# Top-k over 136 candidate sums, decoded for four heads at a time, with the dot products and the last gate stores spread differently over the slabs

## The edit

The top-k of the 16 x 16 sums is done on 136 of them: the 16 best keys of the first half with the 8 best of the second, and the best of the first half with the other 8 of the second. The 16 results are written where they are wanted, and their indices are collected for four heads; then `decode_0` and two calls of `decode` find the keys of the four heads together, and `expert_ids` gives 64 ids at once. The work is now 120 parts (15 for four heads) over slabs 0 to 81 instead of 128 quarters over slabs 0 to 89. Tile 5 comes ahead of tile 3. Dot products are spread at 1.6 a slab up to slab 81 and 2.6 a slab from there (1.33 up to slab 89 and 3.25 before), so 250 are done by the end of the first pass instead of 243. The last of the 16 blocks of gates is stored in four pieces over four slabs, like the others, and the first gates are loaded back four slabs later.

```diff
--- before.py
+++ after.py
@@ -46,6 +46,7 @@
 DOTS = 2 * NK
 SBUF0 = 16512
 ITEMS = 2 * DOTS
+PARTS = 8 * 15
 
 
 def group_slab(g):
@@ -55,12 +56,12 @@
 
 def topk_slab(q):
 
-    return q * 90 // NK
+    return q * 82 // PARTS
 
 
 def dots_by(e):
 
-    return 4 * min(e + 1, 90) // 3 + 13 * max(e - 89, 0) // 4
+    return 8 * min(e + 1, 82) // 5 + 13 * max(e - 81, 0) // 5
 
 
 def items_by(e):
@@ -125,7 +126,8 @@
         iota = at("iota", 51992, P)
         poolw = at("poolw", 52120, 4 * P)
         st = at("stats", 52632, 384)
-        iu = at("index_u32", 53016, 96, U32)
+        iu = at("index_u32", 53016, 192, U32)
+        iu2 = at("topk_u32", 24576 + 9728, 512, U32)
 
         SP_ = at("sparse", 48000, 3840)
         eidx_ = at("expert_ids", 48000 + 2816, 256, U32)
@@ -206,21 +208,20 @@
         s_in = view(A_, 9216, 2, 2, P)
         gel = view(B_, 0, 3, NDEN)
         s_cut = view(B_, 1536, 2, P)
-        comb = B_[:, 1792:2048]
-        comb_cut = B_[:, 2048:2304]
-        eq = view(B_, 2304, 2, TOPK, TOPK)
-        sv = view(B_, 2816, 2, TOPK)
-        sif = view(B_, 2848, 2, TOPK)
-        jf = view(B_, 2880, 2, TOPK)
-        cvh = B_[:, 2912:2928]
-        CV = view(B_, 2944, HEADS, TOPK)
-        IDX = view(B_, 3072, 2, P)
-        CE = view(B_, 3328, HEADS, TOPK)
-        par = view(B_, 3456, 2, 3, P)
+        comb, comb_cut = B_[:, 1792:1928], B_[:, 1936:2072]
+        sv = view(B_, 2080, 2, TOPK)
+        sif = view(B_, 2112, 4, 2, TOPK)
+        jf = view(B_, 2240, 2, 4, TOPK)
+        CV = view(B_, 2368, HEADS, TOPK)
+        IDX = view(B_, 2496, 2, P)
+        CE = view(B_, 2752, HEADS, TOPK)
+        par = view(B_, 2880, 2, 3, P)
+        eq = view(B_, 3648, 4, TOPK, TOPK)
         G_ps = [ps[:, b, :].rearrange("p (t i) -> p i t", i=P) for b in (4, 5)]
-        si_u = iu[:, 0:32].rearrange("p (a b) -> p a b", a=2)
-        ci_u = iu[:, 32:48]
-        jj_u = iu[:, 48:80].rearrange("p (a b) -> p a b", a=2)
+        si_u = [view(b, 0, 4, 2, TOPK) for b in (iu, iu2)]
+        ci_u = [b[:, 128:192] for b in (iu, iu2)]
+        ab_u = view(iu2, 192, 2, 64)
+        t_u = iu2[:, 320:384]
 
         vr = view(A_, 0, 4, D)
         vh = view(vh_, 0, 4, D)
@@ -275,17 +276,22 @@
 
         score_tiles = (4, 5, 0, 1, 2, 3)
         spilled = {1: 0, 2: 1, 3: 2, 5: 3}
-        topk_tiles = (1, 2, 3, 5)
-        softmax_tiles = (0, 4, 1, 2, 3, 5)
-        softmax_step = {t: topk_slab(32 * i + 31) + 1 for i, t in enumerate(topk_tiles)}
+        topk_tiles = (1, 2, 5, 3)
+        softmax_tiles = (0, 4, 1, 2, 5, 3)
+        softmax_step = {t: topk_slab(30 * i + 29) + 1 for i, t in enumerate(topk_tiles)}
         softmax_step[0] = softmax_step[4] = -1
         flip_slab = {t: softmax_step[t] + 3 if t else 4 for t in range(DT)}
 
         def groups_in(e):
             return [g for g in range(NG_DEN) if group_slab(g) == e]
 
-        def quarters_in(e):
-            return [q for q in range(NK) if topk_slab(q) == e]
+        def parts_in(e):
+            return [q for q in range(PARTS) if topk_slab(q) == e]
+
+        def score_unit(q):
+
+            return q // 15 * 4 + q % 15 // 3 if q % 15 < 12 and q % 15 % 3 == 0 else None
+
         x_tiles = [io["x_prompt"][0, P * t:P * t + P, :] for t in range(4)] + \
                   [io["x_sample"][0, P * t:P * t + P, :] for t in range(2)]
         out_tiles = [io["y_prompt"][0, P * t:P * t + P, :] for t in range(4)] + \
@@ -396,14 +402,14 @@
 
             v_first = group_slab(8 * NBLK - 9) + 6
             for e in range(NK):
-                for q in quarters_in(e - 1):
-                    i = q // 4
-                    if q % 4 == 0 and i + 2 < 32:
+                for q in parts_in(e - 1):
+                    i = score_unit(q)
+                    if i is not None and i + 2 < 32:
                         sp.wait_ge(s_read, i + 1)
                         load_scores(i + 2)
                 for b in range(NBLK):
                     for piece in range(4):
-                        if e == group_slab(8 * b + 7) + 1 + (piece if b < NBLK - 1 else 0):
+                        if e == group_slab(8 * b + 7) + 1 + piece:
                             sp.wait_ge(g_ev, 8 * b + 8)
                             store_g(b, piece)
                 if v_first <= e < v_first + 4:
@@ -414,7 +420,7 @@
                     sp.wait_ge(g_mm, NG_DEN)
                     for x in range(4):
                         load_gel(x)
-                if e == v_first + 5:
+                if e == v_first + 9:
                     sp.wait_ge(g_out[1], 16 * 4 * (NBLK // 2))
                     sp.wait_ge(gts_ok, 2)
                     for piece in range(4):
@@ -768,8 +774,8 @@
                 m = n % DOTS
                 if n < DOTS:
                     s, j = m // P, m % P
-                    if j % TOPK == 0:
-                        pool.wait_ge(ids_ok[s], j // TOPK + 1)
+                    if j % 64 == 0:
+                        pool.wait_ge(ids_ok[s], j // 64 + 1)
                 else:
                     s, j = m % 2, m // 2
                 if n >= RING:
@@ -927,67 +933,81 @@
                                                hi[:, k, :].bitcast(F32), ALU.mult, ALU.subtract).then_inc(xn_lo, 1)
             w_split_lo(10)
 
-            def topk_0(s):
+            def topk_0(s, si):
                 for p in range(2):
                     steps.did(nc.vector.max(sv[:, p, 0:8], s[:, p, :]))
                 steps.settle()
                 for p in range(2):
-                    steps.did(nc.vector.max_index(si_u[:, p, 0:8], sv[:, p, 0:8], s[:, p, :]))
+                    steps.did(nc.vector.max_index(si[:, p, 0:8], sv[:, p, 0:8], s[:, p, :]))
                     steps.did(nc.vector.match_replace(s_cut[:, p, :], sv[:, p, 0:8], s[:, p, :], LOWEST))
                 steps.settle()
                 for p in range(2):
                     steps.did(nc.vector.max(sv[:, p, 8:16], s_cut[:, p, :]))
 
-            def topk_1():
+            def topk_1(si, cv):
+
                 steps.settle()
                 for p in range(2):
-                    steps.did(nc.vector.max_index(si_u[:, p, 8:16], sv[:, p, 8:16], s_cut[:, p, :]))
-                steps.did(tt(comb.rearrange("p (a b) -> p a b", a=TOPK),
-                             sv[:, 0, :].unsqueeze(2).to_broadcast([P, TOPK, TOPK]),
-                             sv[:, 1, :].unsqueeze(1).to_broadcast([P, TOPK, TOPK]), ALU.add))
+                    steps.did(nc.vector.max_index(si[:, p, 8:16], sv[:, p, 8:16], s_cut[:, p, :]))
+                steps.did(tt(comb[:, 0:128].rearrange("p (a b) -> p a b", a=TOPK),
+                             sv[:, 0, :].unsqueeze(2).to_broadcast([P, TOPK, 8]),
+                             sv[:, 1, 0:8].unsqueeze(1).to_broadcast([P, TOPK, 8]), ALU.add))
+                steps.did(tt(comb[:, 128:136], sv[:, 1, 8:16], sv[:, 0, 0:1].to_broadcast([P, 8]), ALU.add))
                 steps.settle()
-                steps.did(nc.vector.max(cvh[:, 0:8], comb))
-                steps.did(nc.vector.tensor_copy(sif, si_u))
-
-            def topk_2(cv):
+                steps.did(nc.vector.max(cv[:, 0:8], comb))
+
+            def topk_2(ci, cv):
                 steps.settle()
-                steps.did(nc.vector.max_index(ci_u[:, 0:8], cvh[:, 0:8], comb))
-                steps.did(nc.vector.match_replace(comb_cut, cvh[:, 0:8], comb, LOWEST))
+                steps.did(nc.vector.max_index(ci[:, 0:8], cv[:, 0:8], comb))
+                steps.did(nc.vector.match_replace(comb_cut, cv[:, 0:8], comb, LOWEST))
                 steps.settle()
-                steps.step(nc.vector.max(cvh[:, 8:16], comb_cut))
-                steps.did(nc.vector.max_index(ci_u[:, 8:16], cvh[:, 8:16], comb_cut))
-                steps.did(nc.vector.tensor_copy(cv, cvh))
-
-            def topk_3(idx):
+                steps.step(nc.vector.max(cv[:, 8:16], comb_cut))
+                steps.did(nc.vector.max_index(ci[:, 8:16], cv[:, 8:16], comb_cut))
+
+            def decode_0(b):
                 steps.settle()
-                steps.did(ts(jj_u[:, 0, :], ci_u, 4, None, ALU.logical_shift_right))
-                steps.step(ts(jj_u[:, 1, :], ci_u, 15, None, ALU.bitwise_and))
-                steps.step(nc.vector.tensor_copy(jf, jj_u))
-                steps.step(tt(eq, jf.unsqueeze(3).to_broadcast([P, 2, TOPK, TOPK]),
-                              iota[:, 0:TOPK].unsqueeze(1).unsqueeze(1).to_broadcast([P, 2, TOPK, TOPK]),
+                steps.did(ts(ab_u[:, 0, :], ci_u[b], 3, 15, ALU.logical_shift_right, ALU.bitwise_and))
+                steps.did(ts(ab_u[:, 1, :], ci_u[b], 7, None, ALU.bitwise_and))
+                steps.did(ts(t_u, ci_u[b], 4, 8, ALU.logical_shift_right, ALU.bitwise_and))
+                steps.did(nc.vector.tensor_copy(sif, si_u[b]))
+                steps.settle()
+                steps.step(tt(ab_u[:, 1, :], ab_u[:, 1, :], t_u, ALU.bitwise_or))
```

(83 more changed lines are left out.)

## The computation

```python
D_MODEL = 1024
PEER_HEADS, PEER_NKEYS, PEER_TOPK, PEER_CHUNK = 8, 128, 16, 128

def chunk_fn(xc):                       # 128 tokens
    q = (xc @ wq).astype(jnp.float32).reshape(PEER_CHUNK, PEER_HEADS, 2, PEER_HALF)
    s = jnp.einsum('chpe,hpke->chpk', q, sk)
    sv, si = lax.top_k(s, PEER_TOPK)
    comb = (sv[:, :, 0, :, None] + sv[:, :, 1, None, :]).reshape(PEER_CHUNK, PEER_HEADS, PEER_TOPK * PEER_TOPK)
    cv, ci = lax.top_k(comb, PEER_TOPK)
    i1 = jnp.take_along_axis(si[:, :, 0], ci // PEER_TOPK, axis=-1)
    i2 = jnp.take_along_axis(si[:, :, 1], ci % PEER_TOPK, axis=-1)
    e = i1 * PEER_NKEYS + i2
    g = jax.nn.softmax(cv, axis=-1)
    hid = jnp.einsum('cd,chkd->chk', xc, u[e], preferred_element_type=jnp.float32)
    a = jax.nn.gelu(hid, approximate=False) * g
    out = jnp.einsum('chk,chkd->cd', a, v[e].astype(jnp.float32))
    return out.astype(xc.dtype)
```

## Where the time went without the edit

| what | value |
|---|---|
| time, median of 3 runs | 2050.19 us (2044.76 to 2053.62) |
| the profiled execution | 2054.91 us, span 2053.0 us |
| busy share: TensorE, VectorE, ScalarE, GpSimd | 96%, 82%, 48%, 39% |
| DMA over the span | 585.44 MB, mean 285 GB/s |
| 1220 to 1260 us | TensorE busy 40.00 us (189 matmuls), clock 1.00, DMA 415 GB/s |
| 1340 to 1380 us | TensorE busy 36.46 us (148), clock 0.92, DMA 406 GB/s |
| 1440 to 1740 us | TensorE busy 300.00 us (1322), clock 1.00, DMA 399 GB/s |
| 1740 to 2053 us | TensorE busy 309.23 us (1365), clock 1.00, DMA 373 GB/s |

### Its profile

The page is one execution under the profiler, slowest core; times in us unless marked ns, Lnnn a source line. Parts: engine busy times, 40 slices in busy tenths (PEclk is TensorE's granted clock), DMA queues, the critical chain, the costliest instruction groups (busy, mean ns, idle before and its releaser), DMA issues.

```text
span 2053.0 us, 29195 instructions
## 1 busy us (share of the span) xinstructions
PE 1975.1 (96%) x10186; PEld 1680.2 (82%) x10186; DVE 1689.4 (82%) x3324; ACT 981.3 (48%) x2052; POOL 808.5 (39%) x604
## 2 busy tenths in 40 slices
PE   7999998999999999999999997789999999999999
PEld 7977897997788888888888876677888888888887
DVE  2556427998999999999998885877999999999987
ACT  5255324333678778777778772222232222323231
POOL 0544200001222222222227764654565555565653
PEclk9989899999999999999999998889999999999999
DMA  6100212215788887888889999999999999999996
GB/s 256 41 34 1 113 41 103 93 63 187 250 284 269 281 301 266 300 275 285 271 292 373 414 413 413 377 395 391 378 401 401 407 401 401 395 389 403 391 406 249
DMA packets 205381, 585.44 MB, mean 285 GB/s; under 512 B 20160, under 2 KB 57408, under 8 KB 202944
## 3 DMA queue, kind: packets, MB, share of 16 engines
q1 hardware_dynamic: 130992, 313.19, 40.8%
q0 software_dynamic: 73728, 268.47, 35.2%
q10 hardware_dynamic: 528, 2.10, 0.2%
HBM read 507.13 MB, written 76.55 MB: 284 GB/s over the span
## 4 chain that ended last, share of the span: by engine, by line
PE 82%; DMA 8%; DVE 4%; ACT 2%; SPq 2%; issue 1%; POOL 0%; ACTq 0%; DVEq 0%
PE ps L307 25%; PE ps L308 24%; PE ps L309 24%; PE ps L1357 5%; DMA w_raw<-in_uT 3%; DMA arena_a<-in_uT 1%; PE ps L1251 1%; DMA arena_b<-g_dram 1%; PE ps L1321 1%; DMA w_raw<-gel_dram 1%; SPq L381 1%; DMA ring_a<-in_u_rows,expert_ids 1%; PE ps L1192 1%; DVE ring_b L1062 0%; POOL ring_c L777 0%
## 5 line engine op out<-in xcount | busy, mean ns | idle before, releaser
L307 PE MATMUL ps<-v_hi_slots,w_lo 128*128 128x512 f32 x1024 | 401.0, 392 | 20.4 <-DVE w_lo L1096 20.4
L309 PE MATMUL ps<-v_hi_slots,w_lo 128*128 128x512 f32 x1024 | 400.4, 391 | 0.0
L307 PE MATMUL ps<-feat_hi,w_hi 128*128 128x512 f32 (+1 forms) x936 | 362.4, 387 | 16.6 <-DVE w_lo L994 16.6
L308 PE MATMUL ps<-feat_lo,w_hi 128*128 128x512 f32 (+1 forms) x936 | 353.1, 377 | 0.0
L309 PE MATMUL ps<-feat_hi,w_lo 128*128 128x512 f32 (+1 forms) x936 | 352.7, 377 | 0.0
L683 ACT ACTIVATE w_lo<-arena_a 128x512 fp32r<-128x512 f32 x128 | 81.2, 634 | 512.3 <-PE ps L309 407.3
L777 POOL DMA_INDIRECT ring_a<-in_u_rows,expert_ids x86 | 111.6, 1298 | 356.0 <-DVE ring_a L1062 190.6
L307 PEld LDWEIGHTS ps<-v_hi_slots,w_lo 128*128 128x128 f32 x1024 | 193.8, 189 | 62.0 <-issue 12.0
L309 PEld LDWEIGHTS ps<-v_hi_slots,w_lo 128*128 128x128 f32 x1024 | 193.7, 189 | 40.4
L307 PEld LDWEIGHTS ps<-feat_hi,w_hi 128*128 128x128 f32 x936 | 177.9, 190 | 46.9 <-DVE w_lo L994 18.1
L309 PEld LDWEIGHTS ps<-feat_hi,w_lo 128*128 128x128 f32 x936 | 177.3, 189 | 32.3
(11 more groups left out here) (182 smaller groups left out, 4571.4 us busy)
## 6 DMA issues: line engine op xcount, KB each, us to landing
arena_a<-in_v SPq DMA_DIRECT2D x128, 512.0 KB
w_raw<-in_uT SPq DMA_DIRECT2D x85, 512.0 KB
gel_dram<-arena_b SPq DMA_DIRECT2D x128, 256.0 KB
g_dram<-arena_a SPq DMA_DIRECT2D x64, 512.0 KB
w_raw<-gel_dram SPq DMA_DIRECT2D x128, 256.0 KB
arena_a<-in_uT SPq DMA_DIRECT2D x43, 512.0 KB
w_raw<-in_w_all SPq DMA_DIRECT2D x17, 1024.0 KB, 5.7
arena_b<-g_dram SPq DMA_DIRECT2D x32, 512.0 KB
```

The lines of the kernel that those rows point to most:

```text
L307: nc.tensor.matmul(out, lh, rh, start=first, stop=False)
L308: nc.tensor.matmul(out, lh, rl, start=False, stop=False)
L309: return nc.tensor.matmul(out, ll, rh, start=False, stop=last)
```

## Timing with the edit

The kernel now needs 1.1% less time.

The kernel takes 2027.05 us (median of 4 runs, 2021.84 to 2035.35) where the one before takes 2051.22 us beside it (2044.76 to 2053.62): ratio 0.9891, 95% interval 0.9846 to 0.9936, or 24 us less by the medians and 22 by the ratio. The profiled execution took 2021.84 us, with a span of 2020.0 us.

What follows compares the result with a forecast made beforehand. TensorE sets the first pass's time; the loss is where the passes meet, the DMA full. About 24 us from moved gathers and 1 to 3 from gate stores, VectorE even: 2050 less 26 is 2024 us, range 2008 to 2040.

Steps and rivals of the forecast that it cites:

- Where the kernel loses: Where the passes meet, 1260 to 1440 us: 44 us go to idle time and a lower clock, the DMA full.
- What wins it: the main cause: Last 38 slabs of the first pass: 98 dot products left instead of 123, 25 fewer gathers; gain about 24 us.
- How it was priced: Last 38 slabs: 25 gathers, 1.3 us each, are 32 us of DMA time; a fourth not won, about 24 us gained.
- The price on VectorE: VectorE during the top-k: about 1.5 us of 9 a head saved, faster spread evens it; near 95%, TensorE full.
- The beginning: Before the first slab: VectorE is freed early, which a transfer hides; no gain sized.
- The stores and loads of the gates: Later gate stores unblock the queue somewhat: 1 to 3 us gained.
- The way to slower: Decoding in fours adds half a microsecond a slab, TensorE waits, gates delay the second pass: about 2065 us; slower 0.04.

## Review

### Why the prediction was right, and where its account was too simple

The change gave 24 us (2051.22 to 2027.05) where 26 were forecast. The steps one by one:

**Where the kernel loses.** The prediction said that the loss lies where the two passes over the slabs meet, with the DMA engines full. Right. The last 13 slabs of the first pass, from the last gate product to the first product of the second pass, took 104.5 us before and 83.5 us after; everything else from the first gate product to the last product of the second pass changed by 5 us.

**What wins it: the main cause.** The prediction said that 25 of the dot products for the sample tokens, with their gathers, leave the crowded last 38 slabs of the first pass, and that this is the gain. Right, but for a slip of one: `dots_by` leaves 123 to these slabs before and 99 after, 24 fewer. With the old spread (1.33 and then 3.25 a slab) put back into the changed kernel and all else kept, 23 of the 26 us between the traces were gone, and the time was 2048.96 us, 5 us below the 2054.35 us of the kernel before beside it; by the times, then, about 19 of the 24 us hang on the spread. Of the 23 us 19 lie where the passes meet and 4 in the second pass; whether the 24 that moved or the 7 more that are done by the end of the first pass give the latter was not tried. The mechanism in rows: from 1060 to 1320 us a load of a slab of `u` took 12.9 us to land under the old spread and 7.4 us under the new. TensorE's waits for parts of `u` past 1100 us came to 15.1 us before, to 11.6 us with the old spread put back into the changed kernel, and to 0.8 us after the change. The waits of TensorE past 1100 us, before and then after:

```profile
PE ps L307 <- DVE w_lo L1096: 20.4, 3, 11.6
PE ps L307 <- DVE w_lo L994: 15.1, 2, 12.4
```

```profile
PE ps L313 <- DVE w_lo L1120: 17.5, 3, 8.4
PE ps L313 <- DVE ua_lo L1014: 0.8, 1, 0.8
```

The wait for the low part of `u` (L994, L1014) is gone; the one for the weighted gates at the start of the second pass (L1096, L1120) is nearly what it was. It is the larger part of what is left.

**How it was priced.** This step was too simple, and that its size came out so near is in part luck. The prediction counted 25 gathers of 0.52 MB as 32 us of DMA time and let three fourths of it come back; 23 us did by the traces and about 19 by the times. But bytes by themselves give back less. With 8.7 MB of Gelu stores (21 us of DMA time) taken from the same slabs of the kernel before, 10 us came back; with 7.8 MB of gathers taken away, 4 us; with both, 13 us for 40 us of DMA time. Half of the element work in the late dot products taken from VectorE alone gave 3 us; with the bytes too it was 19 us by the traces, but the times of the runs with the bytes alone and with both, 2036.31 and 2033.95 us, are only 2.4 us apart. A dot product moved away relieves the DMA engines and, by 1.3 us, VectorE; no run prices the two apart, and that VectorE was a second limit there is not shown.

What the waits show is a chain through ScalarE and SyncE's queue. ScalarE applies Gelu to a slab and then splits the `u` of the third slab after it, in this order. The Gelu results have three buffers, so it first waits until the store of three slabs earlier has landed. Before the change that wait lasted 18.2 us at one place, and VectorE and TensorE stood behind it:

```profile
1277.57 0.60 ACT L689 ACTIVATE arena_b<-ps 128x512 f32<-128x512 f32 x1 [18.18 <-DMA gel_dram<-arena_b]
1279.80 1.23 DVE L994 TENSOR_TENSOR w_lo<-w_raw,w_hi 128x1024 fp32r<-128x1024 f32 x1 [13.49 <-ACT w_hi L620]
1281.08 0.79 PE L307 MATMUL ps<-feat_hi,w_hi 128*128 128x512 f32 x1 [12.43 <-DVE w_lo L994]
```

SyncE had issued the store in question only at 1264.28 us, behind the four stores of the last gate block, which took 17.28 us to issue, and it took another 13 us to land. Either part of the change shortens this one wait: TensorE's longest wait for `u` past 1100 us was 3.4 us in the changed kernel with the old spread put back and 4.4 us in it with the old stores put back. Only the new spread takes the sum away; with the old one there were six such waits. From 1180 to 1345 us ScalarE stood for 50.5 us until Gelu stores had landed before the change, for 53.5 with the old spread put back, and for 28.8 after the change. With the bytes of the stores and gathers taken away from the kernel before, 9.6 us of such a wait stood behind the 8.0 us that TensorE still waited at one place. How the gain divides between the DMA engines, this order of work and VectorE stays open.

**The price on VectorE.** The prediction said about 1.5 us saved of 9 a head, eaten up by the faster spread, VectorE near 95% and TensorE full. Right. Over the 136 sums a maximum takes 303 ns (295 was the estimate, 428 before), a search for the indices 294 (420); the big decoding operations take 1218 to 1226 ns for 1024 elements where two of 512 took 2 x 693, which the prediction had counted as no saving. By the shapes' means a head costs 7.6 us now, 1.4 less. VectorE was busy for 134.35 us of 140 from 640 to 780 us (131.96 before) and for 128.63 from 920 to 1060 us, and TensorE for all of both. How near the edge that is: with the old top-k and the new spread VectorE rose to 98%, the stage took 21 us longer than after the change, and the kernel stood at 2056.02 us, no better than before. The shorter top-k, together with the later stores, wins 3 us by itself (5 by the times) and makes room for the rest.

**The beginning.** The prediction said that VectorE is freed early beside the query projection and that this is hidden. Right: from 360 to 440 us VectorE is busy for 62.19 us of 80 instead of 75.25, and the score products from first to last span 144.4 us in both traces, 333.4 to 477.8 us before and 324.3 to 468.7 us after.

**The stores and loads of the gates.** The prediction said 1 to 3 us. With the old order put back the trace was 3 us longer (83.5 to 85.3 us in the stretch, 709.6 to 711.1 us in the second pass), which is within what one trace can tell.

**The way to slower.** It did not come: the decoding for four heads costs VectorE no more than counted, and the gates that are asked for four slabs later held nothing up that shows: the last wait of ScalarE before the second pass, 10.3 us up to 1294.09 us, was for a Gelu store.

### What to carry to other kernels

Work that may be done early belongs where the shared resources have room, and the room must be looked for in each of them: here, from 920 to 1060 us before the change, the DMA engines had 17% and VectorE 5%, and a saving on VectorE that won 3 us by itself (5 by the times) was what let the DMA's room be used, for another 19 to 23. When a stretch loses time with the DMA full, its price is not the bytes: 40 us of DMA time taken away gave 13 us back. Take one thing away at a time, and follow the longest wait back engine by engine; here it led past VectorE to a store that another engine had to wait for. Compare traces between landmarks inside the kernel: the clock of a stage that the change does not touch made 7 of the 33 us between the two traces.

### What the runs showed of the hardware

- The DMA engines kept up 415 GB/s over 80 us (33.16 MB from 1220 to 1300 us before the change). The Trainium skill, "DMA: Bandwidth & Descriptors", section "Where 436 GB/s comes from", puts the ceiling of the ports at 435 GB/s and says that for transfers between HBM and SBUF a limit near 358 GB/s binds, half of what the two cores of a memory stack share. With one core at work the traces stay under the first and go beyond the second, and the measurement decides.
- Idle time costs twice on TensorE. After it had waited 11.6 us before and 8.4 us after the change, the first ten or so products of the second pass began 0.43 us apart and the following ones 0.23; from 1330 to 1340 us before the change the granted clock was 0.50, which is 1.2 GHz. The Trainium skill, "TensorE: Matmul & The Clock Gate", section "Wait — 56ns, not 53.3ns?", gives 426.7 ns from start to start for 512 columns while the array is cold; by that, the trace agrees. Its 0.23 us at full clock are a little above the 215.7 ns that the Trainium skill gives there for the warm array.

The first products of the second pass after the change:

```profile
1305.85 0.77 PE L313 MATMUL ps<-v_hi_slots,w_lo 128*128 128x512 f32 x1 [8.45 <-DVE w_lo L1120]
1306.41 0.63 PE L314 MATMUL ps<-v_lo_slots_a,w_lo 128*128 128x512 f32 x1
1306.84 0.63 PE L315 MATMUL ps<-v_hi_slots,w_lo 128*128 128x512 f32 x1
...
1310.74 0.40 PE L313 MATMUL ps<-v_hi_slots,w_lo 128*128 128x512 f32 x1
1310.98 0.39 PE L314 MATMUL ps<-v_lo_slots_a,w_lo 128*128 128x512 f32 x1
```

- A VectorE pass over 1024 elements takes 1.22 us and one over 512 takes 0.69, so two instructions merged into one of twice the length saved 0.16 us each time.
